# A two-layer hybrid model step: input tiles in rows of 320 columns, at a fixed address distance from the weights

### What does this kernel compute?

```
u = rms_norm(h, norm_mix) @ w_in            # 1024 -> 3092 columns
ssd, retention, gla, rglru = split(u)       # four mixers of 256 columns each
mixed = concat(y_ssd, y_ret, y_gla, y_lru) @ w_out
h  = h + mixed
hn = rms_norm(h, norm_ffn)
h  = h + (silu(hn @ w_gate) * (hn @ w_up)) @ w_down     # 1024 -> 2816 -> 1024
```

### Which lines change?

`xh`, `xl`, `sxh` and `sxl` get rows of `PITCH` = 320 columns, of which 272 are used. Two gaps are put in: 64 bytes before `wh`, 128 bytes before `sxh`. `misc` lies on `lru_0`, `cum_rows` on `hl`, and `p1` on `S_ssd`, `S_gla` and `S_ret`. Since `p1` now lies on state tiles that are stored to memory, ScalarE waits for a layer's stores before it writes `p1` the first time in the layer. Every access to the four tiles names (block, half) instead of a range of columns; `halves` splits a flat row of 544 columns into two of 272 for this. `gh` and `gl` keep their flat rows.

```diff
+PITCH = 320
         h = sb("h", [KT, TOK])
-        xh, xl = sb("xh", [KT, TOK], F32R), sb("xl", [KT, TOK], F32R)
+        xh, xl = (sb(n, [KT, 2, PITCH], F32R)[:, :, :, 0:HALF] for n in ("xh", "xl"))
         raw = sb("raw", [RAWS * KT * P])
+        sb("gap_before_weights", [16])
         wh, wl = sb("wh", [RING * BLOCK], F32R), sb("wl", [RING * BLOCK], F32R)
...
-        misc = sb("misc", [TOK], parts=64)
...
-        cum_rows = sb("cum_rows", [SEQ], F32R)
...
+        early = ExitStack()
+        p1 = early.enter_context(nc.sbuf_tensor("p1", [P, HALF], F32))
+        early.close()
         S_ssd, S_gla, S_ret = sb("S_ssd", [P]), sb("S_gla", [P]), sb("S_ret", [P])
         Vx = sb("Vx", [1024 + 2 * TOK])
         neg_gain = sb("neg_gain", [KT])
+        sb("gap_before_sums", [32])
...
-        sxh = early.enter_context(nc.sbuf_tensor("sxh", [P, 3, KT // 2, HALF], F32R))
-        sxl = early.enter_context(nc.sbuf_tensor("sxl", [P, 3, KT // 2, HALF], F32R))
+        sxh_rows = early.enter_context(nc.sbuf_tensor("sxh", [P, 3, KT // 2, PITCH], F32R))
+        sxl_rows = early.enter_context(nc.sbuf_tensor("sxl", [P, 3, KT // 2, PITCH], F32R))
+        sxh, sxl = sxh_rows[:, :, :, 0:HALF], sxl_rows[:, :, :, 0:HALF]
...
-        p1 = early.enter_context(nc.sbuf_tensor("p1", [P, HALF], F32))
...
         rq, rk, rv = sb("rq", [2, TOK]), sb("rk", [2, TOK]), sb("rv", [2, TOK])
+        early = ExitStack()
+        cum_rows = early.enter_context(nc.sbuf_tensor("cum_rows", [P, SEQ], F32R))
+        early.close()
         hl = sb("hl", [2, STREAM])
...
+        misc = lru_0[0:64, 0, 0:TOK]
...
+        def halves(row):
+            return row.rearrange("p (t n) -> p t n", t=2)
...
-                a(xh[:, m, :], h[:, m, :], ACT.Copy, scale=gain(m)).then_inc(h_squared.sem, 1)
+                a(xh[:, m], halves(h[:, m, :]), ACT.Copy, scale=gain(m)).then_inc(h_squared.sem, 1)
...
                     if m == KT - 1:
+                        act.wait_ge(stored, (layer + 1) * STORES)
                         take_p1(0)
...
-                stt(xl[:, m, :], h[:, m, :], gain, xh[:, m, :].bitcast(F32), ALU.mult,
+                stt(xl[:, m], halves(h[:, m, :]), gain, xh[:, m].bitcast(F32), ALU.mult,
                     ALU.subtract).then_inc(xl_done.sem, 1)
...
-                    cols = slice(half * HALF, (half + 1) * HALF)
...
-                            ins = mm(bank_, wt[:, at:at + P], xx[:, cols], start=(i == 0 and pass_ == 0),
+                            ins = mm(bank_, wt[:, at:at + P], xx[:, half], start=(i == 0 and pass_ == 0),
...
+                def g_operand(k):
+                    hi, lo = operand(k)
+                    return halves(hi), halves(lo)
```

More of the change, by code:

```diff
@@ L578, in next_part @@
                     a(u2[:, 0, :], h[:, m, first], ACT.Copy, scale=gain)
-                    a(xh[:, m, first], h[:, m, first], ACT.Copy, scale=gain).then_inc(x_part.sem, 1)
+                    a(xh[:, m, 0], h[:, m, first], ACT.Copy, scale=gain).then_inc(x_part.sem, 1)
                 else:
                     a(u2[:, 1, :], h[:, m, second], ACT.Copy, scale=gain)
-                    a(xh[:, m, :], h[:, m, :], ACT.Copy, scale=gain).then_inc(x_part.sem, 1)
+                    a(xh[:, m], halves(h[:, m, :]), ACT.Copy, scale=gain).then_inc(x_part.sem, 1)
                 if m >= 3:
@@ L589, in sums_hi @@
                 act.wait_ge(x_summed.sem, x_summed.at(layer, 2 * k + 1))
-                a(xh[:, 2 * k, second], x_sum[:, 3, :], ACT.Copy).then_inc(x_sum_hi.sem, 1)
+                a(xh[:, 2 * k, 1], x_sum[:, 3, :], ACT.Copy).then_inc(x_sum_hi.sem, 1)
                 act.wait_ge(x_summed.sem, x_summed.at(layer, 2 * k + 2))
@@ L603, in _ @@
                 act.wait_ge(x_loaded[m // 2], 16)
-                a(xh[:, m, :], h[:, m, :], ACT.Copy, scale=tz[:, 0, m:m + 1]).then_inc(x_rounded, 1)
+                a(xh[:, m], halves(h[:, m, :]), ACT.Copy, scale=tz[:, 0, m:m + 1]).then_inc(x_rounded, 1)
             hi_first(1)
@@ L937, in _ @@
                 dve.wait_ge(x_rounded, m + 1)
-                stt(xl[:, m, :], h[:, m, :], tz[:, 0, m:m + 1], xh[:, m, :].bitcast(F32), ALU.mult,
+                stt(xl[:, m], halves(h[:, m, :]), tz[:, 0, m:m + 1], xh[:, m].bitcast(F32), ALU.mult,
                     ALU.subtract).then_inc(xl_done.sem, 1)
@@ L1425, in part_low @@
                     dve.wait_ge(x_part.sem, x_part.at(layer, m + 1))
-                    cols = first if m % 2 == 0 else slice(0, TOK)
-                    stt(xl[:, m, cols], h[:, m, cols], par(layer, "norm_ffn", m), xh[:, m, cols].bitcast(F32), ALU.mult,
+                    parts = slice(0, 1) if m % 2 == 0 else slice(0, 2)
+                    stt(xl[:, m, parts], halves(h[:, m, :])[:, parts], par(layer, "norm_ffn", m), xh[:, m, parts].bitcast(F32), ALU.mult,
                         ALU.subtract).then_inc(x_ready.sem, 1)
@@ L1444, in x_sums_low @@
                     dve.wait_ge(x_sum_hi.sem, x_sum_hi.at(layer, 2 * k + 1))
-                    tt(xl[:, 2 * k, second], x_sum[:, 3, :], xh[:, 2 * k, second].bitcast(F32), ALU.subtract).then_inc(x_ready.sem, 1)
+                    tt(xl[:, 2 * k, 1], x_sum[:, 3, :], xh[:, 2 * k, 1].bitcast(F32), ALU.subtract).then_inc(x_ready.sem, 1)
                     dve.wait_ge(x_sum_hi.sem, x_sum_hi.at(layer, 2 * k + 2))
@@ L1645, in part @@
                     if kind == "P1":
-                        return xh[:, 2 * k, first], xl[:, 2 * k, first]
+                        return xh[:, 2 * k, 0], xl[:, 2 * k, 0]
                     if kind in ("P2", "P4"):
-                        cols = first if kind == "P2" else second
-                        return xh[:, 2 * k + 1, cols], xl[:, 2 * k + 1, cols]
+                        half = 0 if kind == "P2" else 1
+                        return xh[:, 2 * k + 1, half], xl[:, 2 * k + 1, half]
                     if kind == "P6":
-                        return xh[:, 2 * k, second], xl[:, 2 * k, second]
+                        return xh[:, 2 * k, 1], xl[:, 2 * k, 1]
                     i = ("P5", "P7", "P3").index(kind)
@@ L1701, in product_7 @@
                     product("P7", p)
+                def g_operand(k):
+                    hi, lo = operand(k)
+                    return halves(hi), halves(lo)
                 def x_operand(k):
-                    return xh[:, k, :], xl[:, k, :]
+                    return xh[:, k], xl[:, k]
                 def dt(_=None):
@@ L2051, in _ @@
                     for half in range(2):
-                        unit_half(OUT0, half, operand, OUT_K, result_ready, steps)
+                        unit_half(OUT0, half, g_operand, OUT_K, result_ready, steps)
                 for m in range(1, KT):
                     for half in range(2):
-                        unit_half(OUT0 + m, half, operand, OUT_K)
+                        unit_half(OUT0 + m, half, g_operand, OUT_K)
                 some, rest = range(KT // 2 - 1), range(KT // 2 - 1, KT // 2)
@@ L2095, in down @@
                     def down(m, half, steps=None):
-                        unit_half(down_unit(g, m), half, operand, range(n), ready if m == 0 else None, steps)
+                        unit_half(down_unit(g, m), half, g_operand, range(n), ready if m == 0 else None, steps)
                     down(0, 0, range(n - 2))
```

### What did one profiled run look like?

How to read it: one execution, slowest core, us unless ns; L and a number is a source line. 1 busy time by engine, 2 the same in 40 slices (tenths; PEclk the granted TensorE clock), 3 DMA queues, 4 the chain that set the end, 5 groups by cost and what they waited for, 6 DMA issues and landing times.

```text
span 1319.2 us, 26928 instructions
## 1 busy us (share of the span) xinstructions
PE 1294.3 (98%) x10781; PEld 1244.7 (94%) x10781; DVE 856.5 (65%) x1697; ACT 706.6 (54%) x1209; POOL 293.3 (22%) x248
## 2 busy tenths in 40 slices
PE   7999999999999999999999999999999999999996
PEld 7988898999999999999999888899999999999996
DVE  6745766478853885378757557655888358835864
ACT  7626355576642674266564264556766246624641
POOL 1101001112242224324411010001123412351250
PEclk9999989999999999999999999999999999999998
DMA  8855745557744774476567475447477347735741
GB/s 266 220 115 139 178 107 115 119 132 168 168 131 107 171 168 129 105 171 172 140 149 161 112 169 145 97 115 166 104 178 193 100 105 173 191 106 105 170 126 68
DMA packets 63387, 189.73 MB, mean 144 GB/s; under 512 B 7584, under 2 KB 8864, under 8 KB 63264
## 3 DMA queue, kind: packets, MB, share of 16 engines
q0 software_dynamic: 27936, 67.12, 30.9%
q1 hardware_dynamic: 30672, 111.95, 26.8%
q10 hardware_dynamic: 4656, 8.95, 2.3%
HBM read 180.33 MB, written 5.43 MB: 141 GB/s over the span
## 4 chain that ended last, share of the span: by engine, by line
PE 88%; DVE 5%; ACT 2%; DVEq 2%; DMA 1%; issue 1%; ACTq 0%
PE bank L1638 47%; PE bank L1667 32%; PE bank L1581 1%; DMA raw<-weights 1%; PE bank L1834 1%; DVE up L1511 1%; DMA wl<-weights 1%; PE bank L1955 0%; PE bank L1961 0%; PE bank L1599 0%; ACT wl L540 0%; PE bank L1593 0%; DVE h L1572 0%; DVE ct L989 0%; DVE lru_x L989 0%
## 5 line engine op out<-in xcount | busy, mean ns | idle before, releaser
L512 POOL DMA_DIRECT2D wl<-weights x194 | 168.2, 867 | 882.4 <-ACT wl L540 871.8
L1638 PE MATMUL bank<-xh,wh 128*128 128x272 f32 x800 | 242.9, 304 | 8.1 <-DVE xl L938 7.8
L541 ACT ACTIVATE wh<-raw 128x512 fp32r<-128x512 f32 (+1 forms) x243 | 197.8, 815 | 89.4 <-PE bank L1638 79.3
L1638 PE MATMUL bank<-xh,wl 128*128 128x272 f32 x800 | 234.1, 293 | 0.0
L1638 PE MATMUL bank<-xl,wh 128*128 128x272 f32 x800 | 233.6, 292 | 0.0
L540 ACT ACTIVATE wl<-raw 128x512 fp32r<-128x512 f32 (+1 forms) x192 | 145.8, 760 | 121.5 <-PE bank L1638 109.4
L1667 PE MATMUL bank<-xh,wl 128*128 128x272 f32 x704 | 203.1, 289 | 0.0
L1667 PE MATMUL bank<-xh,wh 128*128 128x272 f32 x704 | 202.8, 288 | 0.1
L1667 PE MATMUL bank<-xl,wh 128*128 128x272 f32 x704 | 202.8, 288 | 0.0
L1638 PEld LDWEIGHTS bank<-xh,wh 128*128 128x128 f32 x800 | 153.9, 192 | 19.4 <-issue 17.4
L541 ACT ACTIVATE wh<-wsum 128x512 fp32r<-128x512 f32 x176 | 105.2, 622 | 123.5 <-DVE wsum L1408 83.2
(11 more groups left out here) (404 smaller groups left out, 3015.1 us busy)
## 6 DMA issues: line engine op xcount, KB each, us to landing
raw<-weights SPq DMA_DIRECT2D x202, 512.0 KB, 6.1
wl<-weights POOLq DMA_DIRECT2D x132, 256.0 KB, 5.6
wl<-weights POOLq DMA_DIRECT2D x62, 512.0 KB, 7.4
h<-x SPq DMA_DIRECT2D x4, 544.0 KB, 6.1
y<-h SPq DMA_DIRECT2D x4, 544.0 KB, 2.7
rv<-rk ACTq DMA_DIRECT2D x8, 136.0 KB, 2.5
tz<-rq ACTq DMA_DIRECT2D x8, 136.0 KB, 5.4
S<-s_ssd ACTq DMA_DIRECT2D x2, 512.0 KB, 7.3
```

The lines of the kernel that those rows point to most:

```text
L512: nc.gpsimd.dma_start(wl[:, place(j)], weights[n][:, lo:lo + width], accum_op=ALU.add).then_inc(lo_added[BLOCK0[j] % RING], 16)
L541: a(wh[:, place(j)], whole, ACT.Copy).then_inc(hi_done, 1)
L1638: ins = mm(bank_, wt[:, at:at + P], xx[:, cols], start=(i == 0 and pass_ == 0), stop=(i == len(ks) - 1 and pass_ == 2))
```

### How long did it take before?

| tile | before | after |
|---|---|---|
| row pitch of xh, xl, sxh, sxl | 1088 (64) | 1280 (0) |
| xh | 21632 (128) | 21632 (128) |
| xl | 39040 (128) | 42112 (128) |
| wh | 72832 (128) | 79040 (192) |
| wl | 89216 (128) | 95424 (192) |
| sxh | 142656 (64) | 144768 (128) |
| sxl | 155712 (64) | 160128 (128) |
| gh_ret, the first of gh and gl (pitch 1088) | 192160 (160) | 194272 (224) |

### What did the forecast say?

TensorE, busy 98%, bounds the kernel by the time between matmul starts. 12.9 us of pace x 0.92 gives 11.9; 1321.0 - 11.9 = 1309.1, plus 5.4 to the median gives 1314.5 us, range 1308 to 1319 (chance 0.58).

### Faster or slower?

Run time went down by 0.61%.

| | before | after |
|---|---|---|
| median of all runs, us | 1326.3 (6 runs) | 1317.3 (6 runs) |
| lowest, highest | 1322.6, 1328.5 | 1314.4, 1320.2 |
| ratio after to before | | 0.9939, 95% interval 0.9926 to 0.9952 |
| the profiled execution | 1321.0 | 1318.8 |

The kernel became 0.61% faster by the ratio, 8.1 us of 1326; the two medians lie 9.0 us apart. The forecast was 1314.5, a gain of 11.9.

The account below looks back on a forecast made before the run.

Parts of the forecast that it names:

- The pace: Seven feed-forward products and L1638 on x: all at product P4's 123.5 ns a matmul, gaining 8.2 and 4.7 us.
- The mechanism: Large matmuls: streamed row's start less weight block's start, remainder by 256, sets the pace; 192 is the fast one.
- The address alone: Large matmuls: x's own address counts, not its offset from the weights; all products at 125 ns, 1322.9 us; chance 0.15.
- the reversed reading: Weights read from the last column back, so both addresses' sum counts; all at 126.4 ns, 1330.6 us; chance 0.11.
- no effect: Two streams don't disturb each other; pace differences come from something else, such as product order; 1326.4 us; chance 0.08.
- the first triple of P5: First three matmuls of feed-forward product P5: already at 192, yet 127 ns each; laid to other distances behind them.
- gh and gl: L1638's 2880 matmuls on them: distances change by 4096 B, same remainder, cost 0; 45.96 us for 366 stays.
- what of it reaches the end: L1638 and L1667 on the chain: 0.92 of 12.9 us arrives, 11.9 us; VectorE and ScalarE still fit the period.
- waits no longer than 8 us behind the start: TensorE's list of waits: a sign of a right forecast; the wait at the start was 7.8 us before.
- handed back: TensorE's waits on weights grow as GpSimd-queue transfers keep their own time; half the gain lost, 1320.5 us; chance 0.08.
- The new wait on the stores: ScalarE, ahead of a layer's first P1 evacuation: waits for eight stores, already met with 60 us of slack; cost 0.
- The operands in two rows: ScalarE's rounding and VectorE's subtraction write xh, xl with a step; 0 to 0.1 us each for eight, taken as 0.

Follow-up runs that it names:

- d0_s64: The changed kernel without its two gaps, rows of 320 columns kept: 1325.5 us, ratio to before 1.0004.
- p272_gap64: The kernel before, rows of 272 columns, with 64 bytes more ahead of wh: 1326.9 us, one run.
- shift64: The changed kernel with 64 bytes more ahead of xh, so inputs, weights and sums all move by 64: ratio to before 0.9939.
- d128_s0: The changed kernel with gaps of 128 and 192 bytes, giving distance 128 for xh and xl, 0 for sxh and sxl: 1331.6 us, one run.
- d224_s160: The changed kernel with gaps of 32 and 96 bytes, giving distance 224 for xh and xl, 160 for sxh and sxl: 1325.5 us, one run.
- negate_first: The changed kernel with ScalarE's evacuation of P6 and negation of P3's weights moved ahead of the rounding after P4: 1321.8 us, ratio to before 0.9964.
- halffeed_after: The changed kernel with loads of gate and up weight blocks fetching only half their columns: 1315.5 us, ratio to before 0.9932.
- halffeed_before: The kernel before with loads of gate and up weight blocks fetching only half their columns: 1323.1 us, ratio to before 0.9986.

### Why was the prediction right, and which step was off?

**The pace** was right, step by step. P4's pace was forecast for all, 123.5; they run at 123.3. The period was to be 10.37 us; it is 10.36 where TensorE waits for nothing. Gain in the products by pace: 8.2 forecast, 3692 x (125.7 less 123.7 or 123.4) = 7.4 to 8.5 measured. In L1638 on x: 4.7 forecast (the product written there, 2.0 x 2310, is 4.6), 2322 x 2.0 = 4.6 measured.

**The mechanism** was right in that the distance between the streamed row and the weights sets the pace. All weight blocks have one remainder, so no run tells whether it is the block loaded beside the stream, as the prediction says, or the matmul's own. The address alone is refuted by `d0_s64` (same address, slow) and by `p272_gap64` (same address, P1 and P4 change places); the reversed reading by `shift64` (a sum of 192 and one of 64 are equally fast); "no effect" by all. One argument against "no effect" was misread: P1 doesn't follow a product on x but P7, which reads the sums. `p272_gap64` makes the point in its place, since there the products keep their order and P1 and P4 change their paces. What the Trainium skill says of the two read ports ("TensorE: Matmul & The Clock Gate", section "Step-by-step: what each phase is for") would have left the time as it was. The runs differ: one shape at one clock runs at 123.3 to 126.7 ns, and moving the tiles alone changes it. Whether read bandwidth is what is lost no run shows. The prediction supposed that the first triple of P5, slow at 192 before, was slow by the rows of other distances behind it; the same triple takes 0.37 us after, which agrees.

**gh and gl** stayed, as forecast: 45.97 us against 45.96. This is no test of the distance. Their rows, 64 bytes apart by 256, pass through four distances, and they ran at 125.5 too in `d0_s64` and `d128_s0`, where every row has another of the four, and at 125.7 in `d224_s160`, where they are four others.

**The step that failed** is "what of it reaches the end": "0.92 of a gain in them lies on the path", and with it "VectorE's 9.08 and ScalarE's 7.4 still fit in ... VectorE could hold a period at no less than 9.1 us, so it doesn't". 8.1 of 12.6 us arrived, 0.64 (9.0, 0.71, by the medians). The busy time of 9.08 us said nothing of the length of VectorE's round, which is 10.70 us with its drains and its wait for the silu. That round already was longer than TensorE's period; TensorE lived on the lead that VectorE has at the start of a group. The chain of the changed kernel shows the round where L1667 stood before; the rows are start, us and what:

```profile
444.04 1.45 DVEq L1492
454.74 1.44 DVEq L1492
465.79 1.09 DVEq L1492
476.13 1.44 DVEq L1492
```

Once in each round, 10.3 to 11.1 us apart, the chain passes through the same VectorE step. The 648 matmuls that took 81.49 us were to take 80.1; they take 80.9 and 81.2 in the two profiles of after. In `negate_first` they take 79.9: with the ring broken up inside the groups, the pace arrives there in full. That it is the ring of VectorE and ScalarE that binds is shown by the table of the leads and by `negate_first`, which changes ScalarE's order alone and brings VectorE's round to 10.36; that it isn't the loading of raw, by `halffeed_after`, which leaves the waits from P5 to P7. No run got the missing time back as a whole.

How much of the missing time it is can be said for the profiled executions only. Their spans fell by 4.5 us (means of two profiles each, 1320.6 to 1316.1), less than the medians. The waits in the products rose by 3.7 us, from 7.6 to 11.3, or by 4.9 without the gaps below 150 ns. So the products gained 2.9 us of their 7.8. L1638 on x gained 3.1. Everything else took 1.5 us longer, 182.3 to 183.8, which isn't traced. By the granted clock, 72 and 74 of the matmuls of L1638 on x ran at the lower level (1.2 GHz, about 0.23 us apart) before and 84 and 78 after; but `p272_gap64` and `halffeed_before`, in the old layout, have 90 and 101, so that number isn't the change's.

The sign "waits no longer than 8 us behind the start" did not come either: TensorE's list has 10.6 and 9.2 us there after, 7.1 before. The measured 1317.3 lies about midway between the forecast, 1314.5, and "handed back", 1320.5. That rival named the transfers by the GpSimd queue; of the rows that grew, P5 to P7 (ScalarE's evacuation) grew by 2.2 us, P6 to P3 (mostly transfers) by 0.7.

**The new wait on the stores** costs nothing: in the second profile of after n_ret is issued at 220.2 us and lands 6.6 later, and the evacuation it holds back, now L823, starts at 288.0. **The operands in two rows** cost nothing: ScalarE's 544 columns take 0.736 us (0.735 before), and the first matmul starts at 7.57 and 7.73 us (7.77 before).

**The median.** I carried the 5.4 us between the profiled execution and the median over. The first profile of before was a low one by chance, so the forecast for the median was better than the sum it came from. The second profile of before took 1323.9 us, 1.5 below the median of its session. Those of after took 1318.8 and 1317.0 us, 1.5 above and 1.4 below their medians, and 8 to 10 us above the 1309.1 that was forecast for a profiled execution.

### What carries over to other kernels?

Where TensorE is bound by its pace, compute for each matmul the start address of its moving operand less that of the weights, and sort the gaps between starts by that distance: a product that by chance sits at a good one shows the price of the others. Before a gain on the busiest engine is booked, measure the *round* of each neighbour (start to start of one of its instructions), not its busy time; a neighbour whose round is already the longer one takes back what is won. An edit that moves work within a loop has to be followed into the loop's last pass too.

### What did the runs show of the hardware that was not expected?

The pace of 272-column float32r matmuls with a weight load each, by distance (remainder by 256 bytes), ns from start to start: 0: 125.0 to 126.0; 64: 126.0 to 126.7; 128: 126.2 to 126.7; 160: 123.5 to 124.0; 192: 123.3 to 124.1; 224: 125.9 to 126.1 (means of a product or of the units, over all runs in which all rows had that distance). Distances 32 and 96 weren't run alone.

At one distance the pace has steps, not a spread. At 192 it is 123.3 ns for most whole products. In the first profile of after, 27 of the 240 products without a gap of 150 ns or more ran at 126.7 instead, and 27 of 241 in `shift64`. Each such stretch begins behind a wait and ends at a wait or with the group. In the second profile of after none of 239 did. At 0 (`d0_s64`) and at 224 products alternate between 125.3 and 126.7. What chooses the step isn't known.
